# Block 1 of x loaded behind the first piece of w_in, its norm moved between the first tiles of the input projection, and the squares of blocks 1 to 3 on ScalarE

**Trace summary.** How to read it: one execution, slowest core, us unless ns; L and a number is a source line. 1 busy time by engine, 2 the same in 40 slices (tenths; PEclk the granted TensorE clock), 3 DMA queues, 4 the chain that set the end, 5 groups by cost and what they waited for, 6 DMA issues and landing times.

```text
span 847.9 us, 12298 instructions; the slowest of 8 cores (842.9 to 847.9 us)
## 1 busy us (share of the span) xinstructions
PE 772.7 (91%) x4188; PEld 367.7 (43%) x4262; DVE 535.2 (63%) x640; ACT 421.3 (50%) x507; POOL 274.3 (32%) x231
## 2 busy tenths in 40 slices
PE   1268999997999999879999999999999999999996
PEld 0133444543444443334444444444444444444585
DVE  2667898656534487868777777777777732116444
ACT  3358469878677777457545454544545420001021
POOL 0001004322014454412344444435353436444400
PEclk9999999999999999989999999999999999999998
DMA  8999727854251103387222222222222059003523
GB/s 243 342 318 191 118 50 129 143 108 119 51 199 51 50 2 121 129 206 235 40 43 41 39 38 38 38 37 38 38 38 38 12 93 212 1 0 100 199 100 100
DMA packets 29964, 86.70 MB, mean 102 GB/s; under 512 B 4304, under 2 KB 6736, under 8 KB 24656
## 3 DMA queue, kind: packets, MB, share of 16 engines
q0 software_dynamic: 9936, 32.28, 23.2%
q1 hardware_dynamic: 19968, 53.64, 19.0%
HBM read 101.40 MB, written 16.78 MB: 139 GB/s over the span
## 4 chain that ended last, share of the span: by engine, by line
PE 75%; ACT 7%; DMA 6%; issue 5%; DVE 4%; SPq 1%; POOL 0%; DVEq 0%; ACTq 0%; POOLq 0%
PE psum L749 34%; PE psum L769 18%; PE psum L583 11%; DMA stage<-win_p 4%; ACT pbuf L945 3%; PE psum L674 3%; PE psum L586 2%; DMA wring<-ada_p 2%; PE psum L660 2%; PE psum L639 2%; PE psum L642 1%; SPq L341 1%; ACT h L961 1%; ACT lr L937 1%; DVE ntmp L1179 1%
## 5 line engine op out<-in xcount | busy, mean ns | idle before, releaser
L749 PE MATMUL psum<-h,uring 128*128 128x512 bf16 x1380 | 303.2, 379 | 4.0 <-ACT h L961 1.6
L749 PEld LDWEIGHTS psum<-h,uring 128*128 128x128 bf16 x1408 | 137.5, 98 | 169.6 <-issue 4.6
L769 PE MATMUL psum<-gbuf,wd 128*128 128x512 bf16 (+1 forms) x870 | 154.0, 336 | 0.9 <-DVE x2b L1247 0.4
L583 PE MATMUL psum<-hy,wring 128*128 128x512 bf16 x498 | 117.1, 389 | 8.1 <-ACT hy L823 6.8
L769 PEld LDWEIGHTS psum<-gbuf,wd 128*128 128x128 bf16 x880 | 86.0, 98 | 67.2 <-issue 0.8
L480 POOL TENSOR_TENSOR gbuf<-cg,cv 128x1024 bf16<-128x1024 f32 x44 | 103.9, 2365 | 29.6 <-DVE cv L1234 29.3
L994 ACT ACTIVATE cg<-psum,prm 128x1024 f32<-128x1024 f32 x44 | 53.0, 1204 | 91.7 <-PE psum L749 87.3
L945 ACT ACTIVATE pbuf<-psum 128x1024 bf16<-128x1024 f32 (+3 forms) x112 | 77.3, 703 | 38.6 <-PE psum L642 27.2
L1247 DVE SCALAR_TENSOR_TENSOR x2b<-psum,prm,x2b 128x512 f32<-128x512 f32 (+1 forms) x40 | 25.4, 642 | 100.3 <-PE psum L769 100.3
L994 ACT ACTIVATE cv<-psum,prm 128x1024 f32<-128x1024 f32 x44 | 53.0, 1204 | 56.2 <-PE psum L749 53.5
L583 PEld LDWEIGHTS psum<-hy,wring 128*128 128x128 bf16 x512 | 50.3, 99 | 70.5 <-issue 15.6
(11 more groups left out here) (113 smaller groups left out, 848.4 us busy)
## 6 DMA issues: line engine op xcount, KB each, us to landing
uring<-wup_p POOLq DMA_DIRECT2D x44, 256.0 KB, 3.7
xn<-x_p SPq DMA_DIRECT2D x8, 1024.0 KB, 10.1
stage<-ada_p SPq DMA_DIRECT2D x8, 1024.0 KB, 24.2
wring<-ada_p POOLq DMA_DIRECT2D x8, 1024.0 KB, 10.6
xb<-x_p SPq DMA_DIRECT2D x8, 1024.0 KB, 10.0
x2d<-xb SPq DMA_DIRECT2D x8, 1024.0 KB, 7.5
x2b<-x2d SPq DMA_DIRECT2D x8, 1024.0 KB, 9.7
outT<-x2b SPq DMA_DIRECT2D x24, 256.0 KB, 3.0
```

Of the source, the lines that this page charges most:

```text
L583: mm = h.matmul(bank(ip_bank(i)), w[:, kc, mc * 128:(mc + 1) * 128], hy[:, kc, cols(t)], start=kc == 0, stop=kc == 7)
L749: mm = h.matmul(bank(b), uring[n % NU][:, kc, :], h2[:, kc, cols(t)], start=kc == 0, stop=kc == 7)
L769: mm = h.matmul(bank(d % 4, TOK[t][1]), wd[m][:, kc, :], gbuf[kc][:, tok(t)], start=kc == 0, stop=kc == NFC - 1)
```

**Starting point.**

| | before |
|---|---|
| time, median of 3 (lowest to highest) | 849.3 us (848.94 to 849.34) |
| profiled execution: time / span of its slowest core | 849.47 / 847.9 us |
| spans of the 8 cores | 842.9 to 847.9 us |
| busy: TensorE / weight load / VectorE / ScalarE / GpSimd | 772.7 / 367.7 / 535.2 / 421.3 / 274.3 us |
| share of the chain that ended last: PE / ACT / DMA / DVE | 75% / 7% / 6% / 4% |

**Reference program.**

```python
D_MODEL = 1024; SEQ = 2048; D_IN = 2560      # batch 8, one element per core
mod = jax.nn.silu(c) @ ada_w[l] + ada_b[l]   # ada_w: 1024 x 6144
sh1, sc1, g1, sh2, sc2, g2 = jnp.split(mod, 6, axis=-1)
h = modulate(rmsnorm(x, norm1_g[l]), sh1, sc1)   # x * rsqrt(mean(x*x) + eps) * g * (1 + sc1) + sh1
proj = h @ w_in[l]                               # 1024 x 2560
xr, gr, q, k, v = jnp.split(proj, splits, axis=-1)
y_rnn = rg_lru_group(xr, gr, ...)
y_att = chunk_attention_group(q, k, v, rel_bias[l])
x = x + g1 * (jnp.concatenate([y_rnn, y_att], axis=-1) @ w_out[l])
# then RMSNorm, modulation, w_up (1024 x 5632), a causal convolution, silu gate, w_down, RMSNorm
```

**Change tried.** Three things are changed in the first 90 us. In the load queue block 1 of x now comes behind the first piece of `w_in`, where it stood between the second and the third piece of `ada_w`. The sums of squares of blocks 1, 2 and 3 stand behind tiles 3, 6 and 9 on TensorE, where they stood between modulation pieces 1 and 2 and behind tiles 4 and 7. All 8 squares of a block from block 1 on are done by ScalarE, where VectorE did every second one; the other steps are put in a new order in both programs.

```diff
+SQ2 = 1
@@ loads (SyncE)
         load_xn(0)
         load_stage(0)
-        load_stage(1)
+        for i in range(1, 5):
+            load_stage(i)
         load_xn(1)
-        for i in range(2, 5):
-            load_stage(i)
@@ stats1 (TensorE)
-                e.wait_ge("n1_sqa" if kc % 2 == 0 else "n1_sqd", 4 * t + kc // 2 + 1)
+                if t < SQ2:
+                    e.wait_ge("n1_sqa" if kc % 2 == 0 else "n1_sqd", 4 * t + kc // 2 + 1)
+                else:
+                    e.wait_ge("n1_sqa", 8 * t - 4 * SQ2 + kc + 1)
@@ order on TensorE
         mod_piece(0)
         mod_piece(1)
-        stats1(1)
         mod_piece(2)
         mod_piece(3)
         for i in range(VA0):
             ip_part(i, 0, 8)
-            if i == 4:
-                stats1(2)
-            elif i == 7:
-                stats1(3)
+            if i in (3, 6, 9):
+                stats1(i // 3)
@@ squares1 (ScalarE)
-            for kc in range(0, 8, 2):
+            for kc in range(0, 8, 2 if t < SQ2 else 1):
@@ order on ScalarE
         cast(0)
         cast(1)
-        squares1(1)
-        norm1(1)
         cast(2)
         cast(3)
         cast(4)
         h1(0, 0, 4)
+        squares1(1)
+        norm1(1)
+        squares1(2)
         h1(1, 0, 4)
-        squares1(2)
         norm1(2)
         squares1(3)
-        h1(2, 0, 4)
+        h1(2, 0, 8)
         norm1(3)
-        h1(2, 4, 8)
         h1(3, 0, 8)
@@ order on VectorE
             cast(i)
             mod_piece(i)
-        squares1(1)
-        norm1(1, 0, 8)
         for i in range(2, 4):
             cast(i)
             mod_piece(i)
@@
         h1(0)
         cast(4)
-        h1(1)
         e.wait_ge("cast_a", 1)
@@
         for i in range(VA0):
             ip_tile(i)
             if i == 2:
-                squares1(2)
+                norm1(1, 0, 8)
+                h1(1)
             elif i == 5:
-                squares1(3)
                 norm1(2, 0, 4)
             elif i == 6:
                 norm1(2, 4, 8)
-            elif i == 7:
+            elif i == 8:
                 norm1(3, 0, 4)
-            elif i == 8:
+            elif i == 9:
                 norm1(3, 4, 8)
```

**Forecast.** The head was taken as bound by the load queue until 47.5 us and TensorE from about 80; tile 12 9 us later, 10 to 11 with TensorE's slower pace, gave 859.7 us, between 855.5 and 863; slower 0.94.

**Outcome.** Change in run time: +1.6%.

The changed kernel is slower: its time is 1.0159 times that of before (95% interval 1.0137 to 1.0182), which on 849.3 us is 862.8 us. Executions in which some cores ran at a lower granted clock than the rest (four of the changed kernel's six) are left out here, of the experiments too, and every trace is read on a core that kept its clock.

The account below looks back on a forecast made before the run.

Parts of the forecast that it names:

- What bounds the head: Head: load queue until w_in's first half lands at 47.5 us, TensorE from about 80; block 3's last-tile delay reaches the end.
- The gain: Load queue: w_in comes two 1 MB halves earlier, 3.1 us each; tiles 0 to 3 start and end some 6 us earlier.
- The chain: Blocks 1 to 3: sums, Exp, squares, h1, tiles in ScalarE's program order; tile 12 ends near 93.6 us, 9 us later.
- ScalarE's own terms: ScalarE: square 0.54 us, scale-and-shift 0.72, Ln with Exp about 1.3; eight squares 4.3, eight of h1 5.7.
- the pace of TensorE after its waits: TensorE after each stall: a slower pace makes the 9 us delay 10 to 11.
- The strongest way to the other side: Sums don't wait behind tiles, ScalarE's chain overlaps tiles; the 6 us reach the end, 844 us; faster had chance 0.04.

**Why the prediction was right, and which term was too small.**

**The main cause.** The change is 1.59% slower because TensorE takes the sums of blocks 2 and 3 only behind tiles 6 and 9. Those tiles wait for h1 of the block before, so a block's Ln and Exp, its product and its h1 can't begin until two or three tiles of the block before have run. The squares hang on the sums too: eight buffers hold them, and the kernel writes a square of the next block only when the sums have read its buffer. With these two sums alone moved up, behind those of block 1 and behind tile 7, the kernel took 0.9999 times the time of before (0.9990 to 1.0009), though loads, squares and the orders of ScalarE and VectorE stayed as changed. What each of the two moves brings by itself was not run. The eviction of tile 12, the first of block 3, starts at 84.7 us before, 100.1 after, and 85.5 with the two sums moved.

**What bounds the head: right.** The forecast said that a delay of the last tiles of block 3 goes through to the end, because TensorE runs without a gap from there. Tile 14's eviction came 15.4 us later, and the span grew by 14.9.

**The gain: right in kind, 2 us short.** The first piece of w_in was to come earlier by two transfers of 1 MB, and tile 0 some 6 us earlier: its first matmul started at 45.3 us instead of 51.0. Tiles 0 to 3 were to end at 54 and ended at 56.0, because they took 10.7 us:

```profile
45.32 10.73 PE L587 MATMUL psum<-hy,wring 128*128 128x512 bf16 x32 [2.60 <-ACT hy L824]
```

That is about 1.7 us more than before. Tile 0 took 4.5 us to its eviction (3.9 before), and tile 1's eviction came 2.86 us after it (1.73 before): weight loads 0.425 us apart, which before the change ended within tile 0, here go on through most of tile 1. With the old load order under the new order of the engines the kernel was slower still, 1.0234 instead of 1.0159: the load order gains, and is not what made the loss.

**The chain: right, step by step.** The two halves of block 1 were to land at 47.5 and about 51.5 us, and the squares that they release started at 48.4 and 51.6; tile 4 to end at 65.5, and its eviction started at 68.7; the sums of block 2 at 70.7, measured 74.0; tile 8 at 82, measured 86; the sums of block 3 at 85.7, measured 91.2; tile 12 at 93.6, measured 100.0. ScalarE's own terms were exact: eight squares 4.25 us, eight of h1 5.73. Where the forecast had the weight wrong is in naming ScalarE's order as what each block hangs on. With h1 put ahead of the next block's squares on ScalarE the kernel still took 1.0107 times the time of before, and with ScalarE left alone and the two sums moved 0.9999. Its sum had the sums behind the tiles as well, so the number didn't suffer.

**The mis-sized term: the pace of TensorE after its waits.** The forecast allowed 1 to 2 us for it, as one late remark. Tile 12 was 6.4 us later than its sum. Where the sum has 1.7 us for tile 9, that tile took 3.4, at a granted clock of 0.50, the lower of the two levels (1.2 GHz); TensorE had waited 4.7 us and then got one matmul at a time for eight. Tiles 8 and 9, and the stretch of 80 to 88 us (granted clock after the matmuls recorded):

```profile
80.45 8.93 PE L587 MATMUL psum<-hy,wring 128*128 128x512 bf16 x16 [4.70 <-ACT hy L824]
```

```profile
80.00:88.00 8.00, 6.71 (x14) 0.50 1.03 183
```

Of the 6.4 us, 4 are shown to be the clock: with fill matmuls (matmuls of ones that nobody reads) in the waits the granted clock stayed at 1.00 from 55 to 95 us, tile 12's eviction came 4.3 us earlier, and the kernel took 1.0112 times the time of before. The rest is spread over the steps and not taken apart. The forecast time, 859.7 us, fell 3.1 us below the 862.8 measured, which is only just inside its range of 855.5 to 863: the measured interval reaches to 864.8.

The Trainium skill, page "TensorE: Matmul & The Clock Gate", section "Part 1: The HAM clock gate", gives 426.7 ns from matmul to matmul of 512 columns at the low level and 215.7 at the high one. The trace agrees: 3.4 us for the eight matmuls of tile 9 is 0.43 us each, and 1.73 us for a tile at full clock is 0.216.

**The strongest way to the other side did not come.** It was that ScalarE's chain would overlap the tiles and the 6 us reach the end (given as 844 us; 849.3 less 6 is 843.3). The kernel with the two sums moved shows how near this lies: there Ln of blocks 2 and 3 waits no longer for TensorE, and the time comes back to 849.2, not to 844. Its tile 0 starts 6.7 us ahead of its place before (44.35 and 51.03), yet tile 12 comes 0.8 us behind. Between block 1's sums and tile 4, from 56.5 to 63.1 us, TensorE has only the sums of block 2 to do, 1.7 us of work, and waits for squares and h1; tiles 4 to 7 then take 9.8 us (6.9 at full speed), the first matmuls one by one behind h1, at a granted clock that reads 0.80 from 55 to 65 us and 0.86 from 65 to 75. So the earlier start is spent on the wait for block 1's norm and on the slow pace after it.

**The parts don't add up, and need not.** Putting h1 ahead of the next block's squares took the ratio to 1.0107, dividing the squares again to 1.0115, the fill matmuls to 1.0112, and block 1 wholly as before to 1.0091. Each shortens the same chain and the waits that lower the clock; none but the move of the sums removes it. Combinations of them were not run.

**What to carry to other kernels.**

When several engines each run a fixed order, follow one block of data through all of them and look for a step that stands behind another block's consumer: two 1.7 us groups of matmuls at the wrong place in TensorE's order cost 13.5 us here, while the new load order alone is worth some 6. Place a reduction where its input is ready and the engine would wait anyway, not behind the work that depends on the block before. In such a sum, price the matmuls that follow a wait of several microseconds at the slow pace that the trace before already shows (a granted clock of 0.50 from 76 to 78 us, behind waits for h1).

**What the runs showed of the hardware that was not expected.**

The granted clock can read 1.00 where TensorE runs at the slow pace. In the changed kernel it is 1.00 from 46 to 52 us, yet in that stretch weight loads of back-to-back tiles start 0.425 us apart. The weight loads (start us, us, what) of the changed kernel:

```profile
48.68 0.15 PEld L587 LDWEIGHTS psum<-hy,wring 128*128 128x128 bf16 x1 [0.28 <-issue]
49.10 0.15 PEld L587 LDWEIGHTS psum<-hy,wring 128*128 128x128 bf16 x1 [0.28 <-issue]
49.53 0.15 PEld L587 LDWEIGHTS psum<-hy,wring 128*128 128x128 bf16 x1 [0.28 <-issue]
```

So tile 1's eviction came 2.86 us after that of tile 0 (49.84 and 52.70), and tile 2's 1.73 after that. In the kernel with fill matmuls the record does show the low level for the same tiles, 0.50 from 46 to 49 us, and their weight loads stand 0.425 us apart there. The Trainium skill, page "TensorE: Matmul & The Clock Gate", section "Part 1: The HAM clock gate", warns that single records of the clock are not to be fully trusted; this stretch bears it out. The spacing of matmuls or weight loads is the surer sign.
